# Joining both directions' exponents by a predicated copy in the SSD recurrence, with another order of a chunk's products

**Profiler page.** One profiled execution on the slowest core, in us unless ns is written; L12 is line 12 of the kernel. 1 busy time (PEld: TensorE's weight loads), 2 busy tenths in 40 slices (PEclk: granted clock), 3 DMA queues, 4 the chain that ended last, 5 costly groups with the idle time before them and its releaser, 6 DMA issues.

```text
span 2933.2 us, 36790 instructions
## 1 busy us (share of the span) xinstructions
PE 2833.0 (97%) x12912; PEld 2244.0 (77%) x12912; DVE 1997.4 (68%) x3119; ACT 1312.2 (45%) x2578; POOL 594.4 (20%) x818
## 2 busy tenths in 40 slices
PE   7999999999999999999999999999999999999996
PEld 5878787667777878888778787876677788888885
DVE  3657755774788887775647567457757877777656
ACT  4224555455743333345543255553557433333443
POOL 4622222450014530000100222235400000000001
PEclk9999999999999999999999999999999999999998
DMA  7551232204535541243522422331246222214334
GB/s 223 140 147 56 63 106 91 95 27 154 181 129 191 177 164 58 87 155 114 201 94 74 125 63 73 117 130 28 68 141 199 79 80 76 68 58 156 96 115 140
DMA packets 143575, 332.75 MB, mean 113 GB/s; under 512 B 17745, under 2 KB 18417, under 8 KB 143392
## 3 DMA queue, kind: packets, MB, share of 16 engines
q1 hardware_dynamic: 106032, 200.42, 21.7%
q0 software_dynamic: 37360, 129.97, 13.4%
HBM read 264.49 MB, written 67.80 MB: 113 GB/s over the span
## 4 chain that ended last, share of the span: by engine, by line
PE 76%; DVE 11%; issue 5%; POOL 4%; ACT 3%; DMA 1%; SPq 0%; DVEq 0%; ACTq 0%; POOLq 0%
PE A L1076 4%; PE A L1078 4%; PE A L1077 4%; PE G L1076 4%; PE G L638 4%; PE G L1078 4%; PE G L1077 4%; PE G L640 4%; PE G L639 4%; PE A L1128 4%; PE A L1130 4%; PE A L1129 4%; PE G L668 3%; PE G L669 2%; PE G L670 2%
## 5 line engine op out<-in xcount | busy, mean ns | idle before, releaser
L1715 DVE TENSOR_TENSOR wlo<-raw,whi 128x512 fp32r<-128x512 f32 x630 | 437.3, 700 | 483.0 <-ACT whi L1204 480.9
L1204 ACT CAST whi<-raw 128x512 fp32r<-128x512 f32 x630 | 383.2, 619 | 448.6 <-PE A L1130 150.8
L638 PE MATMUL G<-arena_rounded,whi 128*128 128x512 f32 x800 | 330.6, 413 | 7.0 <-DVE wlo L1715 4.2
L640 PE MATMUL G<-arena_rounded,wlo 128*128 128x512 f32 x800 | 316.3, 395 | 0.0
L639 PE MATMUL G<-arena_rounded,whi 128*128 128x512 f32 x800 | 316.2, 395 | 0.0
L1076 PE MATMUL A<-arena_rounded,whi 128*128 128x512 f32 x560 | 222.0, 396 | 1.5 <-DVE wlo L1715 1.0
L1076 PE MATMUL G<-arena_rounded,whi 128*128 128x512 f32 x560 | 221.9, 396 | 0.8 <-DVE wlo L1715 0.7
L1078 PE MATMUL A<-arena_rounded,wlo 128*128 128x512 f32 x560 | 221.5, 396 | 0.0
L1078 PE MATMUL G<-arena_rounded,wlo 128*128 128x512 f32 x560 | 221.5, 395 | 0.0
L1077 PE MATMUL G<-arena_rounded,whi 128*128 128x512 f32 x560 | 221.5, 395 | 0.0
L1077 PE MATMUL A<-arena_rounded,whi 128*128 128x512 f32 x560 | 221.4, 395 | 0.0
(11 more groups left out here) (356 smaller groups left out, 6257.2 us busy)
## 6 DMA issues: line engine op xcount, KB each, us to landing
raw<-w_gu_tiles SPq DMA_DIRECT2D x184, 256.0 KB, 3.3
raw<-w_out_rows SPq DMA_DIRECT2D x144, 256.0 KB, 2.8
raw<-w_tok_tiles SPq DMA_DIRECT2D x96, 256.0 KB, 2.7
raw<-w_in_tiles SPq DMA_DIRECT2D x92, 256.0 KB, 2.8
raw<-sums_of_down SPq DMA_DIRECT2D x88, 256.0 KB, 2.6
raw<-w_down_rows SPq DMA_DIRECT2D x66, 256.0 KB, 2.7
f_by_chunk<-small POOLq DMA_DIRECT2D x24, 512.0 KB, 4.6
arena<-w_down_rows POOLq DMA_DIRECT2D x22, 512.0 KB, 7.4
```

The source lines that it names most:

```text
L638: nc.tensor.matmul(out, whi[:, u % SPLIT_SLOTS, w], hi, start=first, stop=False)
L640: return nc.tensor.matmul(out, wlo[:, u % SPLIT_SLOTS, w], hi, start=False, stop=last)
L1204: nc.scalar.copy(whi[:, u % SPLIT_SLOTS, w], weights_of(u)).then_inc(S["hi_split"], 1)
L1715: tt(wlo[:, u % SPLIT_SLOTS, w], weights_of(u), whi[:, u % SPLIT_SLOTS, w].bitcast(F), ALU.subtract).then_inc(S["lo_split"], 1)
```

**Starting point.**

| | us |
|---|---|
| median of 3 runs | 2930.53 (2929.4 to 2931.39) |
| profiled execution, span from first to last instruction | 2933.2 |
| PE busy | 2833.0 (97%) |
| DVE busy | 1997.4 (68%) |
| ACT busy | 1312.2 (45%) |
| POOL busy | 594.4 (20%) |
| recurrence of the first sequence | about 530 to 656 |
| recurrence of the second sequence | about 1990 to 2106 |

**Reference program.**

```
a_cs  = cumsum(dt * a)                               # within the chunk
decay = exp(where(l >= s, a_cs[l] - a_cs[s], -inf))  # 128 x 128 for each head
cb    = C @ B.T                                      # 128 x 128 for each group
y_diag = (cb * decay) @ (x * dt)                     # inside the chunk
y_off  = (C @ state) * exp(a_cs)                     # from the chunks before
y      = scan(x) + flip(scan(flip(x))) + x * d_skip
out    = rms_norm(y * silu(z))
```

**Modification.** The mask matmuls go. Both directions' exponents are computed without a mask, and DVE copies the backward ones over the forward ones where the source token is later than the target (`copy_predicated` with the 0/1 matrix `later`, made once on POOL). One exponential from PSUM to SBUF follows, and one product with cb; both masses operands are now in SBUF. The joined matrix has only one value on the diagonal, the forward one. The backward direction's share of the diagonal is dt times cb's diagonal for each head, and it is added to the skip coefficient: `with_skip` now first computes `coef = dt_back * cb_diag + skp` (two operations of 128x16 on POOL). To have cb's diagonal as a column, SP stores each chunk's cb to DRAM and reads the 256 diagonal elements back.

`gated` now writes its sum to `yb` in SBUF and signals `y_read` there, so `within(c+1,0)` waits for the first gate operation alone; the second gate operation reads `yb` and the gate, both in SBUF.

The order changes. PE: `within(c,0)`, backward `incoming(c)`, forward `incoming(c)`, `exponents(c+1,0)`, `within(c,1)`, `inner(c+1)`, `state(c)`, `exponents(c+1,1)`. DVE: `masses(c,1)`, `from_behind(c)`, `from_ahead(c)`, `pick(c+1,0)`, `masses(c+1,0)`, `gated(c)`, `pick(c+1,1)`, `next_state(c)`. POOL: the add of the backward product, the add of the forward product, the scaling of the state, the scaling of the next input, `with_skip(c+1)`.

The core of the diff:

```diff
 # SP, in place of the loop over chunks 2 to 7 that loaded exponents
+                for c in range(TT):
+                    if 1 <= c < TT - 1:
+                        sp.wait_ge(S["eb_done"], nth("eb_done", 2 * c))
+                        load_exponents(c + 1)
+                    sp.wait_ge(S["cb_out"], nth("cb_out", c + 1))
+                    sp.dma_start(cb_dram[c], rows[:, (c % 2) * 256:(c % 2 + 1) * 256]).then_inc(S["cb_saved"], 16)
+                    sp.wait_ge(S["cb_saved"], nth("cb_saved", 16 * (c + 1)))
+                    sp.wait_ge(S["yb_ready"], nth("yb_ready", max(0, c - 1)))
+                    sp.dma_start(cb_diag[:, c % 2, :], bass.AP(cb_dram.tensor, c * P * GROUPS * P, [[GROUPS * P + 1, P], [P, GROUPS]]), allow_slow_non_contiguous=True
+                                 ).then_inc(S["diag_in"], 16)
 # PE, exponents
-                            nc.tensor.matmul(to[:, n, :], ident_r[:, :], mask[:, :].unsqueeze(1).broadcast_to([P, 4, P]), start=True, stop=False)
-                            m = nc.tensor.matmul(to[:, n, :], tmp_r[:, less:less + P], tmp_r[:, rhs:rhs + HALF], start=False, stop=True)
-                        m.then_inc(S["eb_done" if d else "ef_done"], 1)
+                            m = nc.tensor.matmul(to[:, n, :], tmp_r[:, less:less + P], tmp_r[:, rhs:rhs + HALF], start=True, stop=True)
+                    m.then_inc(S["eb_done"], 1)
 # PE, within
-                            pe.wait_ge(S["u_ready"], nth("u_ready", c))
+                            pe.wait_ge(S["y_read"], nth("y_read", c))
 # PE, the loop over chunks
                     within(c, 0)
+                    if 0 < c < TT - 1:
+                        pe.wait_ge(S["ef_exp"], nth("ef_exp", 2 * c + 2))
+                        incoming(c, SB + c, p0, "yib_done")
                     if c:
...
                         incoming(c, SF, p3, "yif_done")
+                    if c < TT - 1:
+                        exponents(c + 1, 0)
                     within(c, 1)
                     if c < TT - 1:
-                        exponents(c + 1, 0)
...
                         exponents(c + 1, 1)
-                        if c + 1 < TT - 1:
-                            pe.wait_ge(S["ef_exp"], nth("ef_exp", 2 * c + 4))
-                            incoming(c + 1, SB + c + 1, p0, "yib_done")
 # ACT, once at the start; and with the projections
-            nc.scalar.copy(ident_r[:, :], ident[:, :])
-            nc.scalar.copy(mask_f[:, :], t(0, P))
-            nc.scalar.copy(mask_b[:, :], t(0, P, P)).then_inc(S["scratch"], 1)
+                    nc.scalar.copy(dt_back[:, 4 * i:4 * i + 4, :], A[:, i, 0:4 * 96].rearrange("p (c n) -> p c n", c=4)[:, :, SH:2 * SH])
 # ACT, decays
-                    act.wait_ge(S["ef_done"], nth("ef_done", 2 * c + g + 1))
+                    act.wait_ge(S["picked"], nth("picked", 2 * c + g + 1))
...
-                    act.wait_ge(S["eb_done"], nth("eb_done", 2 * c + g + 1))
-                    nc.scalar.activation(spans(eb_pair(c)), spans(eb_pair(c)), ACT.Exp).then_inc(S["eb_exp"], 1)
 # DVE
+                def pick(c, g):
+
+                    dve.wait_ge(S["eb_done"], nth("eb_done", 2 * c + g + 1))
+                    nc.vector.copy_predicated(by_heads(spans(ef_pair(c))), later[:, :].bitcast(mybir.dt.uint32).unsqueeze(1).broadcast_to([P, GH, P]),
+                                              by_heads(spans(eb_pair(c)))).then_inc(S["picked"], 1)
+
                 def masses(c, g):
...
-                    e = spans(eb_pair(c))
-                    after(tt(e, e, t(2 * g), ALU.add))
...
-                    tt(t(2 * g + 1).rearrange("p (h n) -> p h n", h=GH), e.rearrange("p (h n) -> p h n", h=GH),
+                    tt(by_heads(t(2 * g + 1)), by_heads(t(2 * g)),
                        cb(c, g).unsqueeze(1).broadcast_to([P, GH, P]), ALU.mult).then_inc(S["m_ready"], 1)
 # DVE, gated
-                    y_ = spans(p2)
-                    after(tt(y_, y_, yb(c), ALU.add))
+                    tt(yb(c), spans(p2), yb(c), ALU.add).then_inc(S["y_read"], 1)
+                    dve.wait_ge(S["y_read"], nth("y_read", c + 1))
                     dve.wait_ge(S[f"z_back{c // 4}"], nth(f"z_back{c // 4}", 16))
-                    tt(arena[:, ZT + c, :], y_, arena[:, ZT + c, :], ALU.mult).then_inc(S["u_ready"], 1)
+                    tt(arena[:, ZT + c, :], yb(c), arena[:, ZT + c, :], ALU.mult).then_inc(S["u_ready"], 1)
 # DVE, the loop over chunks
                 for c in range(TT):
                     if c:
+                        masses(c, 1)
+                        if c < TT - 1:
+                            from_behind(c)
                         from_ahead(c)
...
                     if c < TT - 1:
+                        pick(c + 1, 0)
                         masses(c + 1, 0)
...
                     gated(c)
                     if c < TT - 1:
+                        pick(c + 1, 1)
                         next_state(c)
-                        masses(c + 1, 1)
-                    if c + 1 < TT - 1:
-                        from_behind(c + 1)
 # POOL, with_skip
-                    nc.gpsimd.tensor_tensor(heads(yb(c)), heads(arena[:, XTOK + c, :]), skp[:, :].unsqueeze(2).broadcast_to([P, SH, SP_]),
+                    pool.wait_ge(S["diag_in"], nth("diag_in", 16 * (c + 1)))
+                    nc.gpsimd.tensor_tensor(coef[:, :].rearrange("p (g h) -> p g h", g=GROUPS), dt_back[:, c, :].rearrange("p (g h) -> p g h", g=GROUPS),
+                                            cb_diag[:, c % 2, :].unsqueeze(2).broadcast_to([P, GROUPS, GH]), ALU.mult).then_inc(S["pool_step"], 1)
+                    pool.wait_ge(S["pool_step"], step())
+                    nc.gpsimd.tensor_tensor(coef[:, :], coef[:, :], skp[:, :], ALU.add).then_inc(S["pool_step"], 1)
+                    pool.wait_ge(S["pool_step"], step())
+                    nc.gpsimd.tensor_tensor(heads(yb(c)), heads(arena[:, XTOK + c, :]), coef[:, :].unsqueeze(2).broadcast_to([P, SH, SP_]),
                                             ALU.mult).then_inc(S["pool_step"], 1)
 # POOL, the loop over chunks
                 for c in range(TT):
+                    if 0 < c < TT - 1:
+                        pool.wait_ge(S["yib_out"], nth("yib_out", c + 1))
+                        add(c, c, "pool_step")
+                        pool.wait_ge(S["pool_step"], step())
                     if c:
-                        pool.wait_ge(S["yif_done"], nth("yif_done", c))
+                        pool.wait_ge(S["yif_out"], nth("yif_out", c))
+                        add(c, c - 1, "yb_ready")
                         if c < TT - 1:
                             by_head(arena[:, SF, :], arena[:, SF, :], DTOT[0], c, "sf_scaled")
-                        pool.wait_ge(S["yif_out"], nth("yif_out", c))
-                        add(c, c - 1, "yb_ready")
+                    if c + 1 < TT - 1:
+                        pool.wait_ge(S["f_done"], nth("f_done", c + 1))
+                        by_head(arena[:, XW, :], arena[:, XTOK + c + 1, :], WST[0], c + 1, "xw_ready")
                     if c + 1 < TT:
                         if c:
                             pool.wait_ge(S["u_ready"], nth("u_ready", c))
                         with_skip(c + 1)
-                    if c + 1 < TT - 1:
-                        pool.wait_ge(S["f_done"], nth("f_done", c + 1))
-                        by_head(arena[:, XW, :], arena[:, XTOK + c + 1, :], WST[0], c + 1, "xw_ready")
-                        pool.wait_ge(S["yib_out"], nth("yib_out", c + 2))
-                        add(c + 1, c + 1, "pool_step")
-                        pool.wait_ge(S["pool_step"], step())
```

More of the change, by code:

```diff
@@ L269, in encoder @@
         ones = sb("ones", [P, P])
-        ident_r, mask_f, mask_b = (ctx.enter_context(nc.sbuf_tensor(n, [P, P], R)) for n in ("ident_r", "mask_f", "mask_b"))
+        later = sb("later", [P, P])
+        dt_back = sb("dt_back", [P, TT, SH])
+        cb_diag = sb("cb_diag", [P, 2, GROUPS])
+        coef = sb("coef", [P, SH])
         last = ident[:, P - 1:P].broadcast_to([P, P])
@@ L538, in encoder @@
         w_in_sem = [S[f"w_in{i}"] for i in range(RAW_SLOTS)]
-        CONSTS = 10
+        CONSTS = 9
         block = ctx.enter_context(nc.Block())
@@ L609, in _ @@
                                  ).then_inc(S[f"z_back{i}"], 16)
-                for c in range(2, TT):
-                    sp.wait_ge(S["eb_done"], nth("eb_done", 2 * (c - 1)))
-                    load_exponents(c)
+                for c in range(TT):
[8 more added lines that the diff above has]
+                                 ).then_inc(S["diag_in"], 16)
                 load(J_OUT, slice(4, None))
@@ L875, in exponents @@
                     for d in range(2):
-                        to, mask = ((ef_pair(c), mask_f), (eb_pair(c), mask_b))[d]
+                        to = (ef_pair(c), eb_pair(c))[d]
                         if d == 0:
@@ L886, in exponents @@
                             if g:
```

(33 more changed lines are left out.)

32 lines of the change are left out of this document (17 added, 15 removed).

**Effect.** New time over old: 1.0102, so slower.

The changed kernel takes 2963.99 us (median of 4 runs, 2960.66 to 2968.7) against 2930.96 for the one before: 1.0102 of its time, 95% interval 1.009 to 1.0114. 2954 was predicted, with a range of 2921 to 2970. The profiled execution has a span of 2961.2 us, before 2933.2: 28.0 more.

A forecast was written before the change was run, and what follows sets the result against it. It took a POOL and DVE loop of 14.03 us a chunk, not TensorE, as the bound. At 16.12 a chunk, twelve intervals add 25.1, openings -4, ends +2: +23, so 2954 us, range 2921 to 2970.

The forecast's parts named there:

- TensorE is not in the old loop: Recurrence: TensorE, though busy 13.65 us in 14, stands beside the loop, so removing mask products (1.7 us a chunk) gains nothing.
- the old loop: Recurrence before the change: a chain of waits over POOL and DVE instructions that comes back after 14.03 us a chunk.
- Predicated copy, 1.23 us: DVE, twice a chunk: the new copy takes as long as the sum it replaces, 1.23 us.
- Store and diagonal, 5.2 us behind 6.2 of cover: SP's queue, each chunk: store and diagonal read take 2.6 us each, hidden behind 6.2 us of other work.
- small POOL operations 0.3: POOL, each chunk: two new 128x16 operations take 0.3 us each and run while PE and ACT do.
- Loop without interference, 13.53: Recurrence in the new order: instructions at their undisturbed times sum to 13.53 us a chunk, against 14.03 before.
- Three two-input instructions a chunk, 14.42: DVE in the recurrence: both masses and the second gate product, with two SBUF inputs, collide with POOL; chunk 14.42 us.
- The clock, +1.70 in every chunk, 16.12: TensorE in the recurrence: about 2 us idle lowers its clock; a slow product adds 1.70 us, making 16.12 a chunk.
- the lock: DVE instructions with two SBUF inputs and POOL's exclude each other; whoever starts second waits, giving 14.42 us a chunk.
- Openings -2 a sequence: Start of each sequence's recurrence: fewer, earlier exponent matmuls before the first gate save 2 us (0 to 3).
- Ends +1: End of each sequence's recurrence: a copy stands ahead of the next state and adds 1 us.
- The rivals: Whole kernel: shorter loop, 2920, chance 0.17; interference with clock holding, 2933 or 2944, 0.18; new wait, 2961 to 2990, 0.10.

The follow-up runs named there:

- e7: The kernel before without its 128 mask products, both exponentials taken with scale 0: 2936.69 us, ratio 1.0013.
- e8: The changed kernel with the exponential and the gate's sum in PSUM, and the exponents' products of each chunk's second half done twice: 2929.28 us, ratio 0.9983.
- e1: The changed kernel with the first `within` of chunks 1 to 7 done twice: 2950.08 us, ratio 1.0067.
- e2: The changed kernel with the predicated copy of the second half moved between the two gate products on DVE: 2951.82 us, ratio 1.006.
- e5: As e2, with the from-behind scaling also moved ahead of the chunk's second mass product on DVE: 2936.93 us, ratio 1.0011.
- e9: As e8, without the doubled exponents' products: 2950.52 us, ratio 1.0057.
- e6: As e5, with the exponential written to PSUM and read there by the mass products: 2921.25 us, ratio 0.9958.
- e10: The changed kernel with the exponential in PSUM, read there by the mass products, and the first `within` done twice: 2958.21 us, ratio 1.0076.
- e4: The kernel before with the sum of the two exponentials written to SBUF instead of PSUM: 2947.56 us, ratio 1.0051.

**Why the prediction was right, step by step.**

- **TensorE is not in the old loop; the masks' removal buys idle time.** Right: e7, 14.01 against 14.03.
- **Predicated copy, 1.23 us.** Right. After, 556 to 668 (ns min/median/max):

```profile
L1979 DVE COPY_PREDICATED G<-later,G x13: 1207/1217/1219, 560.8 to 656.4; 128x1024 f32<-128x1024 uint32 x13
```

- **Store and diagonal, 5.2 us behind 6.2 of cover; small POOL operations 0.3.** No harm, as forecast, and sized too high. After, the same stretch (DMA: KB, median us to landing):

```profile
products_by_chunk<-rows SPq DMA_DIRECT2D x7, 128.0 KB, 1.7
...
cb_diag<-products_by_chunk SPq DMA_DIRECT2D x7, 1.0 KB, 1.7
```

  1.7 twice, and POOL waited for the diagonal 0.5 us in total, in two of the seven chunks. Of the small operations the second took 0.22 each time; the first took 0.21 where nothing held it, but 0.82 to 1.19 in the four of seven chunks in which it began inside the second gate product. The prediction had 0.3 for it and did not count this collision.
- **Loop without interference, 13.53.** Right: 13.49 in e8, with its instructions in the predicted order.
- **Three two-input instructions a chunk, 14.42.** Right: 14.38 in e1, 14.37 in after's third interval, where the lines shown above come in the order of the prediction's loop: adds, mass product, scaling, second gate product, backward product, add. The groups say it too (after, the same stretch; before, the mass product took 1,224 to 1,226 ns in that stretch):

```profile
L1991 DVE TENSOR_TENSOR small<-small,rows x14: 1225/1227/2893, 556.6 to 658.7; 128x1024 f32<-128x1024 f32 x14
...
L2013 DVE TENSOR_TENSOR arena<-arena x4: 1674/1674/1892, 559.0 to 654.8; 128x1024 f32<-128x1024 f32 x4
...
L2564 POOL TENSOR_TENSOR arena<-arena,scal 128x1024 f32<-128x1024 f32 x12 | 31.5, 2638 | 11.3 <-PE A L833 11.3
```

- **The clock, +1.70 in every chunk, 16.12.** Right in the mean (16.25 and 16.53), wrong in form: it fell in eight of the ten full chunks, and a fall did not cost 1.70 each time. A chunk in which it held cost nothing; one in which it fell cost 0.9 to 4.2 over 14.37, most in the four in which the late forward product also let POOL's scaling begin ahead of the mass product. The prediction named both ways out (some chunks escape, POOL's order adds 1.7 in others), but not that the one sets off the other; that they average to its 1.70 is in part luck. With e1 and e8 the sizes come apart: 16.39 - 14.38 = 2.0 a chunk for the clock and what it sets off, 14.38 - 13.49 = 0.89 for the lock. The new order without either is 0.54 shorter than the old loop (14.03 - 13.49), so that 0.35 of the lock's price is left against the kernel before.
- **Openings -2 a sequence.** Wrong: +2.3 and +2.5. The step was argued from fewer exponent products at half clock, and by itself that part holds (e7's openings are 2.5 and 0.9 shorter). But in the new order the half clock lasted longer: in the first sequence it is 0.50 from 538 to 554 (before, 0.71 from 536 to 552), the first `within` took 3.65 us instead of 1.97, and the gate came 14.4 us after the opening's add instead of 13.65. And the step stopped at the first gate: from it to the next add it is 8.8 instead of 7.2, because the new order puts copy, exponential and backward product there. e2, which takes the copy ahead, has openings of 22.0 and 22.2, e5 21.1.
- **Ends +1.** Too high by 8 in sum: the last interval of each sequence was counted as a full one of 16.12 (+2.1) and +1; measured -1.9 and +0.1.

The sum gave +23, and the span grew by 28: openings 9 too low, last intervals 8 too high, full chunks 2.6 too low, and the 1.5 outside the stage that no step had. That the errors of the openings and of the last intervals cancel is luck. The medians differ by 33, 5 more than the spans. The prediction had put the span 2.7 us over the median of the runs for both kernels; before's is 2.2 over its median of 2930.96, but after's is 2.8 under its own, among runs that spread over 8 us.

The rivals fall: no full chunk is under 14.2, the clock holds in only two of ten, the copy keeps to 1.22, and POOL's wait for the diagonal is 0.5 us in seven chunks.

**What to carry to other kernels.**

Before an operand moves from PSUM to SBUF, count the DVE instructions that then have two SBUF inputs, and look up what POOL runs at that moment: the price is a wait for the rest of the other side's instruction, and a tenth of a microsecond of order decides who pays. An engine at 97% of a stage need not bound it; find the instruction that comes back once a chunk, and what releases it. Time freed on TensorE is worth nothing while another loop sets the chunk (e7), and a wait in which the clock falls costs (21 us, e9 against e8). Filling the wait with work done twice (e1) was worth 14 us against after; moving two DVE instructions and one operand, so that neither the wait nor the collision arises (e6), 43.

**What the runs showed that was not expected.**

Doing four products of 512 columns a chunk twice shortened the program: e8 is 21 us faster than e9. No length of a wait told when the granted clock would fall: it fell behind 0.86 us (e1) and 1.3 (e10), held behind 1.84 in two chunks of after, behind 1.75 in three of e9 and behind 1.2 to 1.4 in nearly all of e4 and e5. What decides stays open. And at a steady clock the chunk is exact: ten intervals of e8 lie within 0.1 us of each other, so that 0.1 us of a chunk can be read from a single profile where the program's time varies by 10.
